# Chunk recurrence of a hybrid decoder layer: another order of exponentials and skip terms on ScalarE, of the masked B on GpSimd, and the causal mask copied into PSUM instead of added by matmul

### Which function is being tuned?

```python
acum = jnp.cumsum(da, axis=2)
causal = jnp.tril(jnp.ones((q, q), dtype=bool))
seg = acum[:, :, :, None] - acum[:, :, None, :]
decay = jnp.exp(jnp.where(causal[None, None, :, :, None, None], seg, -jnp.inf))
cb = jnp.einsum('bcign,bcjgn->bcijg', cc, bc)
y_diag = jnp.einsum('bcijg,bcijgh,bcjghp->bcighp', cb, decay, xs)
decay_to_end = jnp.exp(acum[:, :, -1:] - acum)
chunk_states = jnp.einsum('bcjgn,bcjgh,bcjghp->bcghpn', bc, decay_to_end, xs)
...
y_off = jnp.einsum('bcign,bcghpn,bcigh->bcighp', cc, h_in, jnp.exp(acum))
y = (y_diag + y_off).reshape(bsz, seqlen, SSD_HEADS, SSD_HEAD_DIM)
...
s_y = s_y + ssd_d.astype(f32)[:, None] * s_x
```

### What does the change do?

ScalarE's four skip copies go from the head of a step to its end, behind both exponentials; the wait for GpSimd's add (`k_out`) goes with the second exponential, which writes `k_EA`. GpSimd makes the masked B of step `e + 1` ahead of the skip add of `e - 1`. From the second chunk step on, ScalarE copies the causal mask into banks 2 and 3 as soon as it has read them, and TensorE adds the exponents on top with one matmul per bank instead of two.

```diff
@@ GpSimd
+            def batch_b(e):
+                b, g = (e - 2) // 2, e % 2
+                if e >= 4:
+                    pool.wait_ge(e_st, e - 3)
+                if b == 0:
+                    pool.wait_ge(e_lo, e - 1)
+                gtt(e_bm[:, e % 2, :], e_bt3[:, g, :].bitcast(F32), s_bat[:, b:b + 1].to_broadcast([3 * ST, NS]),
+                    ALU.mult).then_inc(e_b, 1)
+
             for e in range(STEPS):
                 if e >= 2:
                     b, g = (e - 2) // 2, e % 2
-                    if e >= 4:
-                        pool.wait_ge(e_st, e - 3)
-                    if b == 0:
-                        pool.wait_ge(e_lo, e - 1)
-                    gtt(e_bm[:, e % 2, :], e_bt3[:, g, :].bitcast(F32), s_bat[:, b:b + 1].to_broadcast([3 * ST, NS]),
-                        ALU.mult).then_inc(e_b, 1)
+                    if e <= 3:
+                        batch_b(e)
                     pool.wait_ge(k_turned, e + 1)
...
                 if e > 2:
                     decay_prompt_state(e - 1)
+                    if e < STEPS - 1:
+                        batch_b(e + 1)
                     add_skip(e - 1)
@@ TensorE, before_scan
                 if e:
                     pe.wait_ge(k_exp, e)
+                if e > 2:
+                    pe.wait_ge(k_fut, e - 2)
...
-                    if e >= 2:
+                    if e > 2:
+                        last = mm(o, s_acs[:, tk], k_n[:, g, b, :], start=False, stop=True, skip_group_check=True)
+                        continue
+                    if e == 2:
                         mm(o, s_acs[:, tk], k_n[:, g, b, :], start=True, stop=False, skip_group_check=True)
                         last = mm(o, identr[:], mask[:].unsqueeze(1).to_broadcast([q, hn, q]),
                                   start=False, stop=True, skip_group_check=True)
@@ ScalarE
                 if e >= 2:
-                    if e >= 4:
-                        act.wait_ge(k_out, e - 3)
-                    for t in range(4):
-                        tk = slice(P * ((e - 2) // 2), P * ((e - 2) // 2) + P)
-                        last = fn(k_sk[:, g, t, :], mix[:, 4 * g + t, tk], ACT.Copy, scale=s_cp[:, 4 * g + t, 0:1])
-                    last.then_inc(k_skip, 1)
                     act.wait_ge(k_turned, e + 1)
...
                 act.wait_ge(k_bcast, e + 1)
+                if e >= 4:
+                    act.wait_ge(k_out, e - 3)
                 fn(k_EA[:, g] if e >= 2 else e_EA[:, e], bank[:, 7, 0:4 * q].rearrange("p (t i) -> p t i", t=4),
                    ACT.Exp).then_inc(k_ea, 1)
+                if 2 <= e < STEPS - 1:
+                    act.wait_ge(k_exp, e + 1)
+                    fn(bank[:, 2:4, :].rearrange("p a (h i) -> p (a h) i", i=Q),
+                       s_maskr[:].bitcast(F32).unsqueeze(1).to_broadcast([P, HG, Q]), ACT.Copy).then_inc(k_fut, 1)
+                if e >= 2:
+                    for t in range(4):
+                        tk = slice(P * ((e - 2) // 2), P * ((e - 2) // 2) + P)
+                        last = fn(k_sk[:, g, t, :], mix[:, 4 * g + t, tk], ACT.Copy, scale=s_cp[:, 4 * g + t, 0:1])
+                    last.then_inc(k_skip, 1)
```

More of the change, by code:

```diff
@@ L323, in hybrid_step @@
         k_turned = sem("k_turned")
-        k_seg, k_bcast = sem("k_seg"), sem("k_bcast")
+        k_seg, k_bcast, k_fut = sem("k_seg"), sem("k_bcast"), sem("k_fut")
         k_y, k_st = sem("k_y"), sem("k_st")
```

### What did one profiled run look like?

The page is one execution under the profiler, slowest core; times in us unless marked ns, Lnnn a source line. Parts: engine busy times, 40 slices in busy tenths (PEclk is TensorE's granted clock), DMA queues, the critical chain, the costliest instruction groups (busy, mean ns, idle before and its releaser), DMA issues.

```text
span 1194.6 us, 17909 instructions
## 1 busy us (share of the span) xinstructions
PE 1172.1 (98%) x7577; PEld 1105.2 (93%) x7577; DVE 584.2 (49%) x756; ACT 441.8 (37%) x725; POOL 349.6 (29%) x221
## 2 busy tenths in 40 slices
PE   9999999999999999999999999999999999999996
PEld 9999999899999999877899989999998889999995
DVE  7666666643157776676622475111003543444256
ACT  5666645632133323544344452111123322322124
POOL 2112111113212121677574561221220002224332
PEclk9999999999999999999999999999999999999999
DMA  7111110136221101112332334624101232345012
GB/s 289 45 45 40 58 40 19 41 127 210 85 76 38 51 18 42 71 71 78 136 113 94 119 106 155 185 91 171 53 1 71 107 142 90 123 152 180 26 56 91
DMA packets 43727, 110.71 MB, mean 93 GB/s; under 512 B 5584, under 2 KB 26208, under 8 KB 41216
## 3 DMA queue, kind: packets, MB, share of 16 engines
q1 hardware_dynamic: 26560, 87.93, 20.7%
q10 hardware_dynamic: 17088, 21.64, 5.9%
HBM read 89.32 MB, written 20.24 MB: 92 GB/s over the span
## 4 chain that ended last, share of the span: by engine, by line
PE 86%; ACT 4%; DVE 4%; issue 2%; POOL 2%; DMA 1%; ACTq 0%; SPq 0%; POOLq 0%; DVEq 0%
PE bank L674 25%; PE bank L676 24%; PE bank L675 24%; PE bank L848 2%; PE bank L1076 2%; PE bank L1087 2%; POOL mix L625 2%; ACT k_sk L1365 1%; ACT k_L L1374 1%; DVE k_EA L1803 1%; DVE k_EA L1805 1%; PE bank L1064 1%; PE bank L1099 1%; ACT o_res L1536 1%; PE bank L1120 1%
## 5 line engine op out<-in xcount | busy, mean ns | idle before, releaser
L578 POOL TENSOR_TENSOR wlo<-wraw,whi 128x1024 fp32r<-128x1024 f32 x84 | 214.0, 2552 | 702.8 <-ACT whi L1168 702.8
L674 PE MATMUL bank<-xh,whi 128*128 128x352 f32 x1224 | 398.3, 325 | 2.7 <-issue 1.1
L676 PE MATMUL bank<-xh,wlo 128*128 128x352 f32 x1224 | 392.6, 321 | 0.0
L675 PE MATMUL bank<-xl,whi 128*128 128x352 f32 x1224 | 392.5, 321 | 0.0
L674 PEld LDWEIGHTS bank<-xh,whi 128*128 128x128 f32 x1224 | 229.6, 188 | 8.9 <-issue 5.9
L675 PEld LDWEIGHTS bank<-xl,whi 128*128 128x128 f32 x1224 | 230.1, 188 | 0.9
L676 PEld LDWEIGHTS bank<-xh,wlo 128*128 128x128 f32 x1224 | 229.7, 188 | 0.0
L674 PE MATMUL bank<-o_mh,whi 128*128 128x352 f32 (+2 forms) x456 | 148.5, 326 | 1.4 <-ACT z_ss L1398 0.6
L676 PE MATMUL bank<-o_mh,wlo 128*128 128x352 f32 (+2 forms) x456 | 147.6, 324 | 0.0
L675 PE MATMUL bank<-ml,whi 128*128 128x352 f32 (+2 forms) x456 | 147.0, 322 | 0.0
L1168 ACT ACTIVATE whi<-wraw 128x1024 fp32r<-128x1024 f32 x87 | 92.1, 1060 | 122.6 <-DVE o_part L1612 82.9
(11 more groups left out here) (288 smaller groups left out, 1737.6 us busy)
## 6 DMA issues: line engine op xcount, KB each, us to landing
wraw<-in_w_stream SPq DMA_DIRECT2D x92, 512.0 KB, 3.3
partial<-o_part ACTq DMA_DIRECT2D x48, 176.0 KB, 1.9
b_kv<-in_cache_k SPq DMA_DIRECT2D x8, 1024.0 KB, 4.8
b_kv<-in_cache_v SPq DMA_DIRECT2D x8, 1024.0 KB, 4.8
mix<-in_xT SPq DMA_DIRECT2D x8, 528.0 KB, 7.7
o_part<-in_xT ACTq DMA_DIRECT2D x24, 176.0 KB, 2.8
o_part<-partial ACTq DMA_DIRECT2D x24, 176.0 KB, 2.6
wraw<-in_h0T SPq DMA_DIRECT2D x8, 512.0 KB, 3.2
```

Of the source, the lines that this page charges most:

```text
L578: nc.gpsimd.tensor_tensor(lo_of(n), wraw[:, n % RAW, :], hi_of(n).bitcast(F32), ALU.subtract).then_inc(lo_done, 1)
L674: mm(out, lh, rh, start=first, stop=False)
L675: mm(out, lh, rl, start=False, stop=False)
L676: return mm(out, ll, rh, start=False, stop=last)
```

### What were the times without the change?

| what | value |
|---|---|
| median of 3 runs | 1198.63 us (1198.3 to 1199.48) |
| the profiled execution: its time, its span | 1196.54 us, 1194.6 us |
| TensorE (PE) busy in the span | 1172.1 us, 98% |
| VectorE (DVE), ScalarE (ACT), GpSimd (POOL) busy | 584.2, 441.8, 349.6 us |
| chain of work that ended last: L625, L1365, L1374 | 2%, 1%, 1% of the span |
| exponentials into `k_L`, L1374 | 16, from 481.5 to 577.9 us |
| exponent matmuls L923, L924 in one step, from start to start | about 0.23 us each |
| waits shown ahead of TensorE's weight loads in one step | 0.64 (L908, for L1794), 0.22 (L947, for L637), 0.17 us (L975) |
| GpSimd in one step: busy; idle | 5.03 us; 1.13 us ahead of L625, 0.38 us ahead of L604 |

### What was predicted before the run?

TensorE was taken to bound the kernel outside the recurrence, a ring of waits inside it. About 0.6 us a step over 14 steps gave 8.4 us, less a little for handoffs and edges: 1190.8 us, range 1186.8 to 1195.0.

### What happened to the run time?

Faster: a run takes 0.91% less time than it did.

The changed kernel takes 1187.36 us (median of 4 runs, 1186.71 to 1188.42), against 1198.47 us for the kernel before (4 runs, 1197.0 to 1199.48). The ratio is 0.9909, with a 95% interval of 0.9894 to 0.9925. The profiled execution after took 1187.84 us with a span of 1185.8 us, 8.8 us less than the span before.

A forecast was written before the change was run, and what follows sets the result against it.

The forecast's parts named there:

- the two floors: In a recurrence step: GpSimd and VectorE's operations sum to 5.78 us, TensorE's work gives nearly the same, 5.70 us.
- ScalarE's wait for the skip add: In a recurrence step: ScalarE idles 3.55 us until GpSimd's add ends, in a ring of waits setting 6.38 us a step.
- the wait would be met where it was moved: At ScalarE's second exponential, whose buffer the skip add frees: the wait should be satisfied well before; no size given.
- second ring over GpSimd and VectorE: In a step: add 1.29, decay 1.04, state add 0.69, multiply 1.22, first k_EA update to next add 1.54: 5.78 us.
- TensorE's own work: In a recurrence step: a floor of 6.38 - 0.46 - 0.22 = 5.70 us, without two matmuls and the masked-B wait.
- ScalarE's price: In a recurrence step: ScalarE's added 128x1024 mask copy costs about 1.0 us, leaving ScalarE about 4.2 us a step.
- The gain of a step: In the recurrence: each step falls by about 0.6 us, 8.4 us over 14 steps.
- the ring's sum: In a recurrence step: GpSimd and VectorE durations plus 1.54 us from first k_EA update to next add, 5.78 us.
- The deduction of about 0.6 us for handoffs and the edges of the stage: Over the whole recurrence: the 8.4 us gain was reduced by "a little" for handoffs and the stage's edges.
- The rival: In the recurrence: GpSimd's operations stretch beside VectorE's, its 1.5 us waiting stays; step 6.6, kernel about 1202 us; slower 0.04.

### Why was the prediction right, and a little short?

**Main cause.** The kernel got 11.1 us faster (1198.47 to 1187.36 us) because a step of the recurrence fell from 6.39 to 5.67 us: ScalarE's large exponential no longer waits for GpSimd's skip add, and the two floors behind that wait were lowered with it. It took all three parts:

| parts of the change in the kernel | us a step | us |
|---|---|---|
| none (before) | 6.39 | 1198.47 |
| early masked B and copied mask, old order on ScalarE | 6.38 | 1198.0 |
| new order on ScalarE alone | 6.06 | 1193.12 |
| new order and early masked B | 6.06 | 1193.72 |
| new order and copied mask | 6.02 | 1191.53 |
| all | 5.67 | 1187.36 |

**Was ScalarE's wait for the skip add what set the pace? Yes.** The prediction said that the ring from the skip add over ScalarE's copies and exponential, VectorE's multiply and updates and back to the add made the step. With that order left as it was and everything else changed, the kernel took 1198.0 us, as before, and ScalarE still idled 2.63 us ahead of the copies. With the order alone it took 1193.12 us. The forecast that the wait would be met where it was moved also held: the second exponential shows no idle time in the trace after, and starts 0.60 us behind the end of the add that it waits for. No run moves the skip copies and leaves the wait where it was, so the two moves have one price.

**Is there a second ring over GpSimd and VectorE just below? Yes.** It was forecast at 5.78 us and measured at 5.67. From start to start in the trace after: add to decay 1.24, decay to VectorE's state add 1.15, to the multiply 0.61, to the first update of `k_EA` 1.13, to the next add 1.54; together 5.67. With the masked B put back behind the add, which lies in this ring, the step took 6.02 us; the trace shows 0.36 us of masked B between add and decay.

**Is TensorE's own work a floor at nearly the same height? Yes.** The prediction put it at 5.70. With the mask added by matmul again, no weight load of TensorE waited for another engine, its matmuls had no gap and a step took 6.06 us; less four starts that become two, 2 x 0.23 = 0.46, that gives 5.60 for the changed kernel, just under the ring's 5.67. The changed kernel's own trace shows it too. These are the last matmuls of a step (start, duration):

```profile
497.38 1.12 PE L987 MATMUL bank<-k_xd,k_bt 128*128 128x512 f32 x2
...
542.13 1.12 PE L987 MATMUL bank<-k_xd,k_bt 128*128 128x512 f32 x2
...
547.80 1.12 PE L987 MATMUL bank<-k_xd,k_bt 128*128 128x512 f32 x2
...
570.50 1.13 PE L987 MATMUL bank<-k_xd,k_bt 128*128 128x512 f32 x2
```

Up to 542 us TensorE takes (542.13 - 497.38) / 8 = 5.59 us a step, its own pace, while VectorE's multiplies already come every 5.67; from 547.80 on it is held to the ring's (570.50 - 547.80) / 4 = 5.67. Hence the odd look of the table: with the new order in place, the early masked B alone brings nothing, the copied mask alone 0.04 us a step, and both together 0.39, since each lowers one of two floors that stand at 6.02 and 6.06.

That the forecast came so near was partly luck. Its 5.70 is the whole old step less two matmuls (0.46) and the wait for the masked B (0.22); the other waits ahead of weight loads (0.64 and 0.17 us) stayed in the sum without a reason. They do belong there for the most part: with the mask added by matmul, where the matmuls have no gap, the weight loads still stood idle for 0.24, 0.29 and 0.17 us a step.

**ScalarE's price was right and off the path.** The mask copy was priced at about 1.0 us by the exponential of the same size; it takes 1.04, and ScalarE has the time.

**What was mis-sized.** The gain of a step was forecast at 0.6 us and is 0.71; over 14 steps 8.4 against 9.9. The term that failed is the ring's sum: it added durations where the time from start to start counts. The add's row lasts 1.29 us but the decay starts 1.24 us after it; the state add's row lasts 0.69 and the multiply starts after 0.61; the multiply's row lasts 1.21 and the next one starts after 1.13. The handoff from the decay to the state add goes the other way, 1.15 us for a row of 1.04. Together they make the 0.11 us. The rows from before held one of these already: there the first update of `k_EA` starts 1.14 us after the multiply (535.36 - 534.22), and the sum took 1.22. The Trainium skill, in Perfetto Trace Analysis, section GPSIMD Engine Instruction, advises to time GpSimd by the start-to-start spacing of consecutive instructions and not by the reported duration; the trace agrees, with 1.24 against 1.29.

The deduction of about 0.6 us for handoffs and the edges of the stage is not borne out. In the profiled pair the third multiply does come 0.56 us later than before (496.45 against 495.89), but over the six traces it lies anywhere from 495.34 to 497.26, and it is earliest with the new order, the early masked B and the mask by matmul. Of the 3.3 us by which the gain came out larger than forecast (11.1 against 1198.63 - 1190.8 = 7.8), the ring's sum makes 14 x 0.11 = 1.5 and this deduction about 0.6; the rest, about 1.2, is not taken apart by any run, and the clock below has a part in it.

**What stays open.** The two profiled executions differ by 8.7 us (1196.54 and 1187.84), the medians by 11.1. Part of this goes with TensorE's mean granted clock, which differs a little from run to run. Of 13 further runs of the kernel before, the three at 0.996 took 1197.2 us in the mean, the five at 0.995 took 1198.0, the two at 0.994 1199.2 and the three at 0.993 1199.0. The profiled run of before had 0.996, all four runs of the changed kernel 0.995. At 0.995 the gain is 1198.0 - 1187.4 = 10.6 us. The kernel with the old order on ScalarE, whose step is as long as before, agrees: its trace, at 0.995 too, has a span of 1196.1 us, 10.3 more than that of the changed kernel. Why the mean clock differs between runs of one kernel is not known.

**The rival.** That GpSimd's operations would stretch beside VectorE's did not come: the decay lasts 1.04 us as before, and GpSimd's idle time between 500 and 560 us fell from 13.8 to 8.1 us, from about 1.5 to 0.8 us a step.

### What carries over to other kernels?

When a ring of waits is cut, the next ring and the busiest engine's own work decide what the cut is worth: add both up, from start to start, before trusting the wait's length (here 3.55 us of idle time were worth 0.71 us a step). If two floors stand close together, an edit that lowers only one shows little or no gain by itself, so an edit without effect should be tried again together with the one for the other floor, as the early masked B and the copied mask show (6.06 and 6.02 alone, 5.67 together).

A copied start value for a matmul's sum is a way to move work from TensorE to an engine with idle time, 1.04 us on ScalarE here for 0.46 on TensorE. The Trainium skill, in PSUM — Partial Sum Buffer, section The four PSUM rules, says that writes by ScalarE do not touch the marks by which a matmul adds or overwrites, and that a matmul without the start flag adds where an earlier matmul has left the mark. It also says that only a start value of 0 is safe either way, and that any other should go through a matmul or be added later. No run here tests these rules; in this kernel the first chunk step still writes both banks by matmul with the flag set, ahead of all copies.

### What did the runs show that was not expected?

TensorE's granted clock drops for some microseconds at the start of the recurrence, in all six kernels. In the changed kernel (windows of 2 us; columns: window, length, busy time of PE, PEld, DVE, ACT and POOL, granted clock, DMA share, GB/s):

```profile
480.00:482.00 2.00, 2.00 (x18) 1.58 (x16) 1.23 (x3) 1.34 (x3) 1.46 (x3) 1.00 0.00 0
482.00:484.00 2.00, 0.57 (x17) 0.46 (x16) 1.95 (x4) 2.00 (x5) 1.12 (x2) 1.00 0.01 4
484.00:486.00 2.00, 2.00 (x16) 2.00 (x16) 1.46 (x6) 0.88 (x4) 0.39 (x1) 0.69 0.00 0
486.00:488.00 2.00, 2.00 (x9) 1.81 (x8) 0.77 (x2) 1.13 (x2) 1.66 (x3) 0.50 0.00 0
488.00:490.00 2.00, 2.00 (x9) 1.71 (x8) 1.57 (x2) 2.00 (x5) 0.57 (x2) 0.50 0.02 8
490.00:492.00 2.00, 2.00 (x18) 1.79 (x18) 0.34 (x2) 0.76 (x3) 0.04 (x1) 0.60 0.67 266
492.00:494.00 2.00, 2.00 (x15) 1.47 (x15) 1.88 (x3) 0.00 (x0) 1.89 (x3) 1.00 0.62 201
```

TensorE was busy for only 0.57 us of the window from 482 to 484; after it the clock is granted at 0.50, the lower of its two levels (1.2 GHz), until about 491.6. The mean from 482 to 494 us was 0.72 in this kernel and 0.86 in the one before. That near-idle window is not needed for the drop: with the new order alone the clock stood at 0.50 from 480 to 482 us already, and TensorE had been busy throughout the 16 us before. So what sets it off stays open. At the low clock TensorE's work takes longer: the eight matmuls with the carried state (L972) took 1.91 us at 488.19 and 1.05 us at 528.93. The first steps are slower than the rest (7.41 us between the second and the third multiply, 489.04 to 496.45), and by a different amount in each trace, which blurs differences of a microsecond or two between single runs.
